# An encoder layer with 32 experts: the order in which the experts are visited

**Trace summary.** The page is one execution under the profiler, slowest core; times in us unless marked ns, Lnnn a source line. Parts: engine busy times, 40 slices in busy tenths (PEclk is TensorE's granted clock), DMA queues, the critical chain, the costliest instruction groups (busy, mean ns, idle before and its releaser), DMA issues.

```text
span 1044.8 us, 15364 instructions
## 1 busy us (share of the span) xinstructions
PE 958.2 (92%) x5092; PEld 594.6 (57%) x5093; DVE 432.8 (41%) x1116; ACT 267.0 (26%) x552; POOL 112.3 (11%) x122
## 2 busy tenths in 40 slices
PE   6979999898899989986899999999999999899986
PEld 6768887566788975875444444334434443444442
DVE  3963223676457344284334333333323233323216
ACT  3433213766540334011211111111111111111110
POOL 0600000300015001242010000000000000000001
PEclk9989999999999999986999999999999999999998
DMA  9643223111222221345189999999999999999315
GB/s 342 229 120 144 82 81 112 40 55 59 82 80 82 81 81 33 129 170 219 69 311 422 422 423 425 422 425 425 422 423 425 425 424 422 425 425 424 143 48 225
DMA packets 50125, 255.88 MB, mean 245 GB/s; under 512 B 7776, under 2 KB 9824, under 8 KB 29600
## 3 DMA queue, kind: packets, MB, share of 16 engines
q1 hardware_dynamic: 44256, 248.60, 59.1%
q0 software_dynamic: 2752, 4.20, 1.1%
q10 hardware_dynamic: 3072, 2.46, 0.8%
HBM read 248.89 MB, written 11.34 MB: 249 GB/s over the span
## 4 chain that ended last, share of the span: by engine, by line
PE 61%; DMA 23%; DVE 8%; ACT 3%; issue 2%; POOL 1%; SPq 0%; ACTq 0%; DVEq 0%; POOLq 0%
DMA units<-in_w_up 22%; PE PS L1762 16%; PE PS L1400 7%; PE PS L1401 7%; PE PS L1402 7%; PE PS L1774 5%; PE PS L1700 4%; PE PS L1507 2%; PE PS L1523 2%; DVE w_lo L939 2%; PE PS L1622 1%; PE PS L1668 1%; PE PS L1390 1%; DVE H L926 1%; PE PS L1610 1%
## 5 line engine op out<-in xcount | busy, mean ns | idle before, releaser
L1764 PE MATMUL PS<-units,Q 128*64 128x512 f32 x560 | 246.9, 594 | 0.0
L1762 PE MATMUL PS<-units,Q 128*64 128x512 f32 x416 | 183.2, 594 | 17.1 <-issue 13.9
L1774 PE MATMUL PS<-units,Q 128*64 128x512 f32 x280 | 126.5, 596 | 5.2 <-issue 4.8
L1762 PEld LDWEIGHTS PS<-units,Q 128*64 128x64 f32 x416 | 55.4, 137 | 131.1 <-issue 131.1
L1776 PE MATMUL PS<-units,Q 128*64 128x512 f32 x280 | 127.0, 598 | 0.0
L1324 DVE TENSOR_TENSOR Q<-lnB,PS 64x256 f32<-64x256 f32 x70 | 26.8, 422 | 166.4 <-ACT lnB L848 166.3
L848 ACT ACTIVATE lnB<-PS 64x256 f32<-64x256 f32 x70 | 23.1, 382 | 242.0 <-PE PS L1764 242.0
L582 POOL DMA_INDIRECT y_dram<-R,sidx x32 | 29.8, 932 | 502.4 <-DVE sidx L1311 271.4
L1764 PEld LDWEIGHTS PS<-units,Q 128*64 128x64 f32 x560 | 74.7, 137 | 0.0
L1774 PEld LDWEIGHTS PS<-units,Q 128*64 128x64 f32 x280 | 35.7, 136 | 68.2 <-issue 66.2
L1400 PE MATMUL PS<-aT_hi,w_hi 128*128 128x512 f32 (+1 forms) x200 | 71.4, 357 | 0.0
(11 more groups left out here) (260 smaller groups left out, 1683.3 us busy)
## 6 DMA issues: line engine op xcount, KB each, us to landing
units<-in_w_up SPq DMA_DIRECT2D x32, 2048.0 KB, 22.5
units<-in_w_down SPq DMA_DIRECT2D x32, 2048.0 KB, 20.4
units<-in_w_gate SPq DMA_DIRECT2D x24, 2048.0 KB, 18.0
H<-in_w_gate SPq DMA_DIRECT2D x8, 2048.0 KB, 24.5
units<-in_w_in SPq DMA_DIRECT2D x4, 2048.0 KB, 8.3
units<-in_xkv SPq DMA_DIRECT2D x3, 2048.0 KB, 14.5
units<-in_w_out SPq DMA_DIRECT2D x2, 2048.0 KB, 7.7
units<-in_xq SPq DMA_DIRECT2D x2, 2048.0 KB, 8.4
```

The source lines that it names most:

```text
L1762: nc.tensor.matmul(PS[0:HALF, s, :], xgT(u)[:, k, slots], gate[:, k, :], start=(k == 0), stop=(k == KC - 1))
L1764: last = nc.tensor.matmul(PS[HALF:P, s, :], xgT(u)[:, k, slots], up_w(u)[:, k, :], start=(k == 0), stop=(k == KC - 1))
L1774: nc.tensor.matmul(PS[0:HALF, 5 + s, :], hidT(u)[:, k, slots], down_w(u)[:, k, 0:512], start=(k == 0), stop=(k == FC - 1))
```

**Starting point.**

| | before |
|---|---|
| median of 3 runs | 1046.88 us (1044.06 to 1047.04) |
| profiled execution, its own time | 1046.52 us |
| span of its profile | 1044.8 us |
| TensorE busy | 958.2 us (92%) |
| VectorE busy | 432.8 us (41%) |
| GpSimd busy | 112.3 us (11%) |
| GpSimd's last step on `place_q` (line 579) | 480.33 us, 0.63 us long |
| VectorE's last step after waiting for it (line 1243) | 490.57 us |
| last 64-row expert product copied (line 1329) | 1010.52 us |

**Reference program.**

```python
for g in range(N_GROUPS):              # 4
    for e in range(EXPERTS_PER_GROUP): # 8
        hid = jax.nn.silu(xt @ w_gate[g, e]) * (xt @ w_up[g, e])
        y = y + ((gate[:, g, e:e + 1].astype(hid.dtype) * hid) @ w_down[g, e]).astype(jnp.float32)
return layer_norm(ALPHA * h + y)
```

**Change tried.** GpSimd writes another row of numbers into `place_q`. Ranks 0 to 5 keep their places, ranks 6 to 23 fill the places between, and the eight most populated stand apart: rank 31 at place 14, rank 30 at place 22, ranks 24 to 29 at places 31, 30, 6, 26, 10 and 18. The row is now written by twelve iota instructions instead of one.

```diff
-            link(nc.gpsimd.iota(place_q.rearrange("p (t r) -> p t r", t=NT), [[1000, NT], [1, NE]], base=0, channel_multiplier=0,
-                                allow_small_or_imprecise_dtypes=True))
+            by_tile = place_q.rearrange("p (t r) -> p t r", t=NT)
+
+            def ranks(start, end, step, pattern, first):
+
+                link(nc.gpsimd.iota(by_tile[:, :, start:end:step], [[1000, NT]] + pattern, base=first, channel_multiplier=0,
+                                    allow_small_or_imprecise_dtypes=True))
+
+            ranks(0, 6, 1, [[1, 6]], 0)
+            for c in range(3):
+                ranks(7 + c, 31, 4, [[3, 6]], 6 + c)
+            for place, rank in ((6, 26), (10, 28), (14, 31), (18, 29), (22, 30), (26, 27), (30, 25), (31, 24)):
+                ranks(place, place + 1, 1, [[1, 1]], rank)
             nc.gpsimd.tensor_scalar(place_q, place_q, tile_q, None, ALU.add).then_inc(sort_const_ok, 1)
```

**Forecast.** In the expert loop TensorE and weight transfers were taken as almost level, with transfers setting the pace. Waits saved, 17 us, less about 5 us of additional gathers gave 12 us net: 1034.5 us, range 1029 to 1041.

**Outcome.** The edit saved 1.3% of the run time.

The changed kernel takes 1032.84 us (median of 4 runs, 1030.1 to 1035.58) against 1046.74 us for the kernel before (median of 4 runs too, one more than above): a ratio of 0.9873, with a 95% interval from 0.9842 to 0.9904. The span of its profile is 1031.6 us, 13.2 us shorter than before.

What follows compares the result with a forecast made beforehand.

Steps and rivals of the forecast that it cites:

- The waits that vanish: TensorE's weight waits ahead of gate and up matmuls, about 690 to 930 us: 2.1 us for some eight pairs, 17 us saved.
- The additional gathers: One more pair of experts needs doubled gathers, twice 3.86 less 2.07 us, and 1.2 us of turning: about 5 us cost.
- the lead: Behind each crowded visit weights get ahead: a backlog of some 15 us, draining 2.1 us a pair, not gone by the end.
- The strongest way to the other side: Transfer queue runs dry behind doubled visits, waits return on refill, only extra gathers remain: 1052 us; slower by over 0.3%: 0.05.

**Why the prediction was right.**

It was right in the direction, in the mechanism and, within 1.7 us, in the time (1034.5 us forecast, 1032.84 us measured). One of its steps, how large a lead can become, was wrong.

**The main cause.** In the expert loop the weight transfers of a pair take 30.3 us and TensorE's work on it 28.0 us. Besides the very first expert, two have more than 64 tokens: each has about 10 us of additional products (24 steps of 0.43 us), and a pair that holds one or both has about 5 us of additional gathers and transposes. In the order by token count these two come last of the 32 visits, when the transfers are all but finished, and every visit that starts between 655 and 929 us waits for weights. Placed 14th and 22nd (counted from 0), their extra work falls where TensorE would wait anyway. The loop's length, from the first copy of an expert product to the last, shows the balance:

| order and transfers | time, us | loop, us | pairs with doubled gathers | loop beyond that without weight waits, us |
|---|---|---|---|---|
| before | 1046.74 | 487.4 | 2 | 22.6 |
| after | 1032.84 | 474.1 | 3 | 4.1 |
| crowded at 28 and 31 | 1049.48 | 490.2 | 3 | 20.2 |
| crowded at 14 and 15 | 1036.9 | 477.2 | 2 | 12.4 |
| crowded at 4 and 5 | 1043.78 | 484.4 | 2 | 19.6 |
| before, half the down bytes | 1025.0 | 464.8 | 2 | 0 |
| after, half the down bytes | 1029.43 | 470.0 | 3 | 0 |

The last column is the loop less that of the run with light transfers and as many doubled pairs, of which the first pair is one in every order. The light transfers are those with half of each down block left out. The change saves 22.6 − 4.1 = 18.5 us of weight waits and pays 470.0 − 464.8 = 5.2 us for one more pair with doubled gathers: 13.3 us net. That this is also 487.4 − 474.1 follows from how the column is made and proves nothing. Two other readings bear the 18.5 us out: eight pairs at 30.3 − 28.0 = 2.3 us each are 18.4 us, and the rows of TensorE's waits ahead of the gate products fall from 18.3 us in 19 waits to 3.4 us in 4. From 560 to 1000 us, before:

```profile
PE PS L1762 <- issue: 12.3, 9, 1.6
PE PS L1762 <- DMA units<-in_w_up: 6.0, 10, 0.8
```

and after:

```profile
PE PS L1772 <- issue: 2.0, 2, 1.3
PE PS L1772 <- DMA units<-in_w_up: 1.4, 2, 0.8
```

The rows alone fall by 14.9 us; a wait costs some 0.2 us more than its row says (last section). Outside the loop a later start (0.8 us in these traces) and a shorter end (0.7 us, mostly the last scatter, 3.12 us after 3.90 us) cancel.

**The waits that vanish**, forecast at 17 us, were 18.5 us. The forecast counted eight pairs, which holds, at 2.1 us each, taken from the wait rows. That was a little low: a pair lost 30.3 − 28.0 = 2.3 us, because a wait costs more than its row. The 2.1 us also shared 13 rows among six pairs where they are the waits of six and a half, 1.95 us each. That the "issue" waits were late weights was a reading by the landing time alone; with lighter transfers, both kinds vanished.

**The additional gathers**, forecast at about 5 us, were 5.2 us, and with the transfers lightened in both orders the change made the kernel 4.43 us slower. The twelve short GpSimd steps in place of one took 2.64 us more and still ended 6.7 us before they were needed.

**The step that failed** was the lead: "the backlog of some 15 us for each crowded visit drains at 2.1 us a pair, so it isn't gone by the end". In the changed kernel it wasn't gone by the end, and the rate was about right; the size of the backlog that counts was not, because the lead of the weights is bounded by the buffers. In the changed kernel an up block landed in 23.0 us before the first crowded visit, 13.1 us behind it and 18.0 us some 60 us later; the second brought it to 10.1 us, and it was at 19.4 us by 950 to 980 us. The lead is thus some 10 to 13 us, of which each pair uses 2 to 3. With both crowded experts together at places 14 and 15, some 26 us of extra work should by that step have lasted twelve pairs; the transfers fell to a share of 0.70 for want of free buffers, and the waits were back at 896 us, less than five pairs behind the second crowded visit. At places 4 and 5 the lead was used up at 764 us and most of the gain was lost (1043.78 us). So it matters that the second crowded visit comes well after the first, here eight places, when part of the first one's lead has been used and there are buffers to fill, and that the loop ends 126 us behind the second. The prediction had no such condition; that the change meets it was luck. No run changed the number of buffers or tried another spacing, so how far apart is best stays open.

**The strongest way to the other side**, a transfer queue that runs dry and brings the waits back, was half real. The queue did run dry (shares of 0.91 and 0.85 in 30 us windows), but a dry queue only caps the lead: in the two runs with the crowded experts side by side the waits returned four and a half and five pairs later, when the queue was full again, and in the changed kernel the loop was over by then.

**What parting the two crowded experts does by itself** is a loss: parted but at places 28 and 31 the kernel took 1049.48 us, against 1046.44 us before on the same chip.

While they were saturated, the transfers moved 424 GB/s. The Trainium skill's page "DMA: Bandwidth & Descriptors", section "Where 436 GB/s comes from", names 435 GB/s as the ceiling of the ports; the trace agrees in that it stayed just below. By that page a pair's transfers would take an estimated 30.3 × 424 / 435 = 29.5 us, still longer than TensorE's 28.0 us, so the transfers themselves leave little to gain.

**What to carry to other kernels.**

Where tiles of uneven compute share one steady stream of equal transfers, put the heavy ones where the light ones before and after would wait for data, not at the end; and leave enough light ones between them for the lead to be used in part, since a second heavy tile next to the first finds few free buffers to fill. Read that lead from the time between a transfer's issue and its landing: here it fell from 23 us to between 10 and 13 us behind a heavy tile, and when it was back near 23 us the waits were back. To learn what such an order can bring at most, run both orders once with so few bytes moved that the waits vanish: what is left then is compute, and the price of the order itself.

**What the runs showed that was not expected.**

A wait of TensorE costs more than its row says. The waits ahead of the gate products of the kernel before add up to 18.3 us in 19 rows from 560 us to the end of the loop, and the loop was 22.6 us longer than without them: 0.23 us more for each wait. The other orders with whole blocks give 0.18 to 0.21 us. The chain shows about the same amount: the first matmul behind a wait for weights takes 0.64 us where those that follow take 0.42 us.

A wait that the profile puts down to "issue" can be one for data. 12.3 of those 18.3 us were named so, and they vanished when fewer bytes were moved, while the "issue" waits of 0.3 us ahead of the down products stayed in every kernel.
